# Split query tiles, 80-pair key choice, and GpSimd lower halves in a two-layer expert model step

**Profiler page.** The page is one execution under the profiler, slowest core; times in us unless marked ns, Lnnn a source line. Parts: engine busy times, 40 slices in busy tenths (PEclk is TensorE's granted clock), DMA queues, the critical chain, the costliest instruction groups (busy, mean ns, idle before and its releaser), DMA issues.

```text
span 2637.8 us, 54662 instructions
## 1 busy us (share of the span) xinstructions
PE 2579.1 (98%) x19336; PEld 2280.9 (86%) x19336; DVE 1788.1 (68%) x3581; ACT 1311.9 (50%) x2640; POOL 257.2 (10%) x359
## 2 busy tenths in 40 slices
PE   8988899999999999999999999999999999999998
PEld 6777689999998887877799999978999999888786
DVE  4735569968897555553677777738996889655554
ACT  1344224457776444443455555522446777544443
POOL 0035100000000100000013333310000000100000
PEclk9999999999999999999999999999999999999999
DMA  5321044554445656557013333323555444565653
GB/s 174 119 72 36 16 144 161 178 174 153 160 153 176 223 188 213 188 183 252 21 30 92 92 92 90 93 93 124 172 175 166 160 153 160 194 208 188 215 190 121
DMA packets 112868, 382.08 MB, mean 145 GB/s; under 512 B 17465, under 2 KB 21818, under 8 KB 112130
## 3 DMA queue, kind: packets, MB, share of 16 engines
q1 hardware_dynamic: 94706, 324.40, 37.1%
q0 software_dynamic: 17936, 54.67, 6.8%
HBM read 373.94 MB, written 5.06 MB: 144 GB/s over the span
## 4 chain that ended last, share of the span: by engine, by line
PE 91%; DVE 5%; issue 1%; ACT 1%; DMA 0%; DVEq 0%; POOL 0%; SPq 0%; ACTq 0%; POOLq 0%
PE ps L827 90%; DVE arena L1632 2%; DVE ring_lo L1632 1%; ACT arena L2430 1%; DVE arena L1636 1%; DVE arena L1761 1%; PE ps L1171 0%; PE ps L893 0%; PE ps L1176 0%; ACT L2430 0%; DVE arena L1647 0%; DMA cst<-in_consts 0%; DVE xbuf L1632 0%; ACT w_hi L2430 0%; DVE arena L1650 0%
## 5 line engine op out<-in xcount | busy, mean ns | idle before, releaser
L1632 DVE TENSOR_TENSOR ring_lo<-ring,w_hi 128x1024 fp32r<-128x1024 f32 x512 | 625.8, 1225 | 413.8 <-ACT w_hi L2430 409.0
L2430 ACT ACTIVATE arena<-ps 128x256 f32<-128x256 f32 (+24 forms) x995 | 411.1, 431 | 750.4 <-PE ps L827 689.0
L2430 ACT ACTIVATE w_hi<-ring 128x1024 fp32r<-128x1024 f32 x512 | 542.4, 1059 | 364.3 <-PE ps L827 353.8
L827 PE MATMUL ps<-x_hi,w_hi 128*128 128x264 f32 x2048 | 592.0, 289 | 2.9 <-DVE ring_lo L1632 2.9
L827 PE MATMUL ps<-x_hi,ring_lo 128*128 128x264 f32 x2048 | 581.7, 284 | 0.0
L827 PE MATMUL ps<-x_lo,w_hi 128*128 128x264 f32 x2048 | 581.7, 284 | 0.0
L827 PE MATMUL ps<-w_hi,h_lo 128*128 128x512 f32 x1024 | 406.5, 397 | 0.0
L827 PE MATMUL ps<-w_hi,h_hi 128*128 128x512 f32 x1024 | 403.8, 394 | 1.1 <-issue 1.1
L827 PE MATMUL ps<-ring_lo,h_hi 128*128 128x512 f32 x1024 | 401.0, 392 | 0.0
L827 PEld LDWEIGHTS ps<-x_hi,w_hi 128*128 128x128 f32 x2048 | 386.3, 189 | 4.3 <-issue 4.3
L827 PEld LDWEIGHTS ps<-x_lo,w_hi 128*128 128x128 f32 x2048 | 386.2, 189 | 0.0
(11 more groups left out here) (176 smaller groups left out, 2551.7 us busy)
## 6 DMA issues: line engine op xcount, KB each, us to landing
ring<-in_wstream SPq DMA_DIRECT2D x608, 512.0 KB, 3.3
arena<-in_cache_t POOLq DMA_DIRECT2D x128, 128.0 KB, 2.3
arena<-in_cache_n POOLq DMA_DIRECT2D x128, 128.0 KB, 2.3
arena<-in_mla_w POOLq DMA_DIRECT2D x1, 3072.0 KB, 10.3
arena<-in_state POOLq DMA_DIRECT2D x4, 512.0 KB, 4.0
out_wkv_s<-arena POOLq DMA_DIRECT2D x4, 512.0 KB, 4.6
arena<-in_cache_t SPq DMA_DIRECT2D x128, 16.0 KB, 1.8
arena<-in_consts SPq DMA_DIRECT2D x1, 1536.0 KB
```

The costliest lines, as they stand in the source:

```text
L827: return nc.tensor.matmul(out, lhsT, rhs, start=start, stop=stop, **kw)
L1632: return v.tensor_tensor(out, a, b, op)
L2430: return nc.scalar.activation(out, in_, func, **kw)
```

**Old kernel.**

| what | value |
|---|---|
| time, median of 3 runs | 2642.7 us (2641.64 to 2644.8) |
| span of the profiled execution | 2637.8 us |
| the three timed executions | 2642.7, 2644.8, 2641.64 us |
| TensorE busy (PE) | 2579.1 us, 98% of the span |
| VectorE busy (DVE) | 1788.1 us, 68% |
| ScalarE busy (ACT) | 1311.9 us, 50% |
| GpSimd busy (POOL) | 257.2 us, 10% |
| chain that ended last | PE 91%, DVE 5%, issue 1%, ACT 1% |
| granted TensorE clock | 9 tenths or more in all 40 slices |

**Reference program.**

```python
def block(xb):                                            # peer_ffn
    q = (xb @ w_q).reshape(PEER_BLOCK, PEER_HEADS, 2, PEER_D_KEY // 2)
    s = jnp.einsum('thcd,cnd->thcn', q, sub_keys)         # 8 heads x 2 lists x 128 keys
    s1, i1 = lax.top_k(s[:, :, 0], 16)
    s2, i2 = lax.top_k(s[:, :, 1], 16)
    cand_s = (s1[..., :, None] + s2[..., None, :]).reshape(PEER_BLOCK, PEER_HEADS, 256)
    cand_e = (i1[..., :, None] * 128 + i2[..., None, :]).reshape(PEER_BLOCK, PEER_HEADS, 256)
    top_s, top_pos = lax.top_k(cand_s, 16)
    experts = jnp.take_along_axis(cand_e, top_pos, axis=-1)
    gate = jax.nn.softmax(top_s, axis=-1)
    act = jax.nn.gelu(jnp.einsum('thkd,td->thk', u_tab[experts], xb))
    return jnp.einsum('thk,thkd->td', gate * act, v_tab[experts])
```

**Modification.**

- Query tiles 2 to 15 of each layer are split like expert tiles: ScalarE makes the upper half, GpSimd the lower one, TensorE 24 fp32r products in place of eight f32 products. Tiles 0 and 1 stay whole (`WHOLE = 2`).
- The lower halves of expert tiles 0 to 35 (`FIRST_LOW = 36`) of each layer are made by GpSimd, those from 36 on by VectorE as before. VectorE's choice of keys is no longer paced in between.
- Only 80 of the 256 sums of the two lists of 16 are formed (16 with the first key, 7x8 with the next seven, 8 more), and the best 16 are taken of those; the place in that list is turned back into two ranks.
- The one-hot choice of keys works on f16 with four tokens' columns interleaved and sums by folding in halves.
- ScalarE takes the exponentials of the gates at tile 21 (`EXP_AT`) and not at 28.

```diff
+WHOLE = 2
+FIRST_LOW = 36
-EXP_AT = 28
+EXP_AT = 21
+        query_upper = lambda g: upper_of(g + 2)
...
+            def query_lowers(layer):                       # GpSimd
+                for g in range(WHOLE, 16):
+                    n = TILES[f"wq{layer}"] + g
+                    w.next(qhi_ready)
+                    nc.gpsimd.tensor_tensor(lower_of(n), slot(n).rearrange("p c m -> p (c m)"),
+                                            query_upper(g).bitcast(F32), ALU.subtract).then_inc(qlo_ready, 1)
+                for e in range(FIRST_LOW):
+                    n = TILES[f"peer{layer}"] + e
+                    pool.wait_ge(hi_ready, 2 * P * layer + e + 1)
+                    nc.gpsimd.tensor_tensor(lower_of(n), slot(n).rearrange("p c m -> p (c m)"),
+                                            upper_of(e).bitcast(F32), ALU.subtract).then_inc(first_low, 1)
...
-                            last = mm(ps[:, g % 2, 0:T], wt[:, c, :], xn[:, c, :], c == 0, c == DC - 1)
+                        if g < WHOLE:
+                            for c in range(DC):
+                                if g == 0:
+                                    w.next(xn_part)
+                                last = mm(ps[:, g % 2, 0:T], wt[:, c, :], xn[:, c, :], c == 0, c == DC - 1)
+                        else:
+                            if g == WHOLE:
+                                pe.wait_ge(xlo_ready, layer + 1)
+                            w.next(qlo_ready)
+                            split = (query_upper(g), lower_of(first + g))
+                            for c in range(DC):
+                                for k, (i, j) in enumerate(PASSES):
+                                    last = mm(ps[:, g % 2, 0:T], split[i][:, c * P:(c + 1) * P], x_half[j][:, c, :],
+                                              c + k == 0, c == DC - 1 and k == 2)
...
-                    pe.wait_ge(lo_ready, lo0 + n + 1)
+                    if n < FIRST_LOW:
+                        w.next(first_low)
+                    else:
+                        pe.wait_ge(lo_ready, lo1 + n + 1)
...
+            def pair_sums(out, first, second, shape):
+                d = len(shape)
+                tt(out[..., 0:TOPK], first[..., 0:1].broadcast_to(shape + [TOPK]), second, ALU.add)
+                tt(out[..., TOPK:TOPK + 56].rearrange("p i (a b) -> p i a b" if d == 2 else "p (a b) -> p a b", b=8),
+                   first[..., 1:8].unsqueeze(d + 1).broadcast_to(shape + [7, 8]),
+                   second[..., 0:8].unsqueeze(d).broadcast_to(shape + [7, 8]), ALU.add)
+                return tt(out[..., TOPK + 56:CAND], first[..., 8:TOPK], second[..., 0:1].broadcast_to(shape + [8]), ALU.add)
...
-                    take(i, 0)
-                    own(take(i, 1))
+                    for n in (32, 16, 8):
+                        for k in range(2):
+                            last = fold(k, n)
+                        own(last)
...
-                split, work = [0], [0]
+                split, work = [FIRST_LOW], [0]
...
-                    if h == 5:
-                        pace(WHI * PACE)
-                    choose_head(h, pace if h >= 5 else no_pace)
+                    choose_head(h, no_pace)
-                choose_samples(pace)
-                gates(pace)
+                choose_samples(no_pace)
+                gates(no_pace)
                 pace(TURN_AT * PACE)
...
+                def query_half(g):                         # ScalarE
+                    n = first + g
+                    act.wait_ge(slot_in[n % RING], 16 * (n // RING + 1))
+                    fn(query_upper(g), slot(n).rearrange("p c m -> p (c m)")).then_inc(qhi_ready, 1)
+
+                for g in range(WHOLE, WHOLE + WHI):
+                    query_half(g)
                 for g in range(17):
                     if g < 16:
                         act.wait_ge(tile_used, first + g + 1)
+                        if WHOLE <= g < 16 - WHI:
+                            query_half(g + WHI)
```

More of the change, by code:

```diff
@@ L51 @@
 TOPK = 16
+CAND = TOPK + 7 * 8 + 8
 SR = PH * NS
@@ L371, in build @@
         i16u = A(2 * 16 * TOPK).bitcast(U32).rearrange("p (i g k) -> p i g k", i=2, g=16)
[L372 to L375, removed]
+        cand = A(2 * CAND, 2, CAND)
+        cand2 = A(2 * CAND, 2, CAND)
+        eqs = [A(PH * 128).bitcast(F16).rearrange("p (g n) -> p g n", n=64) for _ in range(2)]
+        tabs = [A(PH * 32).bitcast(F16).rearrange("p (h n u) -> p h n u", h=PH, u=4) for _ in range(2)]
+        abh = A(2 * P).bitcast(F16).rearrange("p (i k n) -> p i k n", i=2, k=2)
+        top_low = A(P)
         ts16 = A(2 * PH * TOPK, 2, PH, TOPK)
@@ L382, in build @@
         qb = [A(NP_), A(NP_)]
-        key_of = lambda i, k: i16f[:, i].rearrange("p (h two) k -> p h two k", two=2)[:, :, k, :
-                                                   ].unsqueeze(2).broadcast_to([P, PH, TOPK, TOPK])
-        eq_rows = lambda e: e.rearrange("p h (a b) -> p h a b", a=TOPK)
         assert top[0] <= FIXED, (top[0], FIXED)
@@ L395, in build @@
         i16sf = A(2 * TOPK, 2, TOPK)[0:SR]
-        cands = A(256)[0:SR]
-        cands2 = A(256)[0:SR]
+        cands = A(CAND)[0:SR]
+        cands2 = A(CAND)[0:SR]
+        lows = A(TOPK)[0:SR]
         eqss = [A(256, TOPK, TOPK)[0:SR] for _ in range(2)]
@@ L533, in build @@
         q_copied = sem("q_copied")
+        qhi_ready = sem("qhi_ready")
+        qlo_ready = sem("qlo_ready")
+        first_low = sem("first_low")
         s_copied = sem("s_copied")
@@ L764, in sample_experts @@
                     output_rows(t)
+            query_lowers(0)
             sample_experts(0)
@@ L798, in _ @@
                 page_rows(n)
+            query_lowers(1)
             sample_experts(1)
@@ L905, in peer @@
                             fill(5, 1)
-                        for c in range(DC):
-                            if g == 0:
-                                w.next(xn_part)
-                            last = mm(ps[:, g % 2, 0:T], wt[:, c, :], xn[:, c, :], c == 0, c == DC - 1)
+                        if g < WHOLE:
[12 more added lines that the diff above has]
+                                              c + k == 0, c == DC - 1 and k == 2)
                         last.then_inc(tile_used, 1)
@@ L944, in experts @@
                 u0 = TILES[f"peer{layer}"]
-                lo0, s0, h0 = 2 * P * layer, NSETS * layer, P * layer
+                lo1, s0, h0 = (2 * P - FIRST_LOW) * layer - FIRST_LOW, NSETS * layer, P * layer
                 parts = lambda e: (upper_of(e), lower_of(u0 + e))
-                pe.wait_ge(xlo_ready, layer + 1)
                 marks[layer] = list(taken)
@@ L973, in outputs @@
                 def outputs(n, it=0):
-                    pe.wait_ge(lo_ready, it * 15 + (lo0 + P + n + 1))
+                    pe.wait_ge(lo_ready, it * 15 + (lo1 + P + n + 1))
                     pe.wait_ge(h_ready, it * 15 + (h0 + n + 1))
@@ L1714, in choose_head @@
                        for i in range(2) for k in range(2)], pace)
[L1715 to L1721, removed]
+                first, second = v16[:, :, 2 * h], v16[:, :, 2 * h + 1]
+                own(pair_sums(cand, first, second, [P, 2]))
+                pace(400)
                 top16([(ts16[:, i, h], posu[:, i, h], cand[:, i], cand2[:, i]) for i in range(2)], pace)
@@ L1726, in choose_samples, with places @@
                 top16([(v16s[:, k], i16su[:, k], Ss[:, k], Ss2[:, k]) for k in range(2)], pace)
-                shape = [SR, TOPK, TOPK]
-                own(tt(cands.rearrange("p (a b) -> p a b", a=TOPK), v16s[:, 0].unsqueeze(2).broadcast_to(shape),
-                       v16s[:, 1].unsqueeze(1).broadcast_to(shape), ALU.add))
+                own(pair_sums(cands, v16s[:, 0], v16s[:, 1], [SR]))
                 pace(400)
                 top16([(ts16s, posus, cands, cands2)], pace)
+            def places(a, b, part):
+                own(v.scalar_tensor_tensor(part, a, 9.0, b, ALU.is_ge, ALU.mult))
+                own(tt(b, b, part, ALU.subtract))
+                own(v.scalar_tensor_tensor(part, a, -1.0, part, ALU.add, ALU.add))
+                v.tensor_scalar(a, a, 1.0, 8.0, ALU.is_equal, ALU.mult)
+                own(v.tensor_scalar(part, part, 0.0, None, ALU.max))
+                own(tt(b, b, a, ALU.add))
+                return v.tensor_copy(a, part)
             def gates(pace):
                 for i in range(2):
-                    v.tensor_copy(i16f[:, i], i16u[:, i])
                     best, pos = ts16[:, i], posu[:, i].rearrange("p h k -> p (h k)")
@@ L1739, in gates @@
                     tt(best, best, smax[:, i].broadcast_to([P, PH, TOPK]), ALU.subtract).then_inc(gate_in, 1)
-                    v.tensor_scalar(abu[:, i, 0, :], pos, 4, None, ALU.logical_shift_right)
-                    own(v.tensor_scalar(abu[:, i, 1, :], pos, 15, None, ALU.bitwise_and))
+                    v.tensor_scalar(abu[:, i, 0, :], pos, 3, None, ALU.logical_shift_right)
```

(54 more changed lines are left out.)

**Estimate beforehand.** TensorE was taken to set the pace where the change acts. From 2642.7 us, 20.7 us for split query tiles and 3.0 us for VectorE's relief were subtracted and 5 us of stalls added: about 2624 us, range 2616 to 2640 us.

**Outcome.** About level: a run takes 0.33% more time than it did.

The changed kernel took 2652.8 us (median of 6 runs, 2649.95 to 2653.52) against 2643.6 us for the kernel before, run beside it: a ratio of 1.0033, with a 95% interval of 1.0022 to 1.0043. It became slower, by 0.33%, and 2624 us had been forecast.

A forecast was written before the change was run, and what follows sets the result against it.

The forecast's parts named there:

- A split query tile saves 0.74 us, 20.7 us in all.: Query stage, TensorE: a tile takes 3.27 us instead of 4.01 us; fourteen tiles in each of two layers give 20.7 us.
- The first split tile also came later than allowed: Query stage: the first split query tile was expected to wait for its lower half, about 1 us per layer.
- VectorE's choice and its lower halves are mostly off the path, so that at most 3 us change there.: First expert tiles: TensorE idled only 1.6 and 1.4 us, so cheaper choice and 72 moved halves return at most 3.0 us.
- GpSimd keeps up, with 2.36 us per subtraction.: Lower halves on GpSimd: 2.36 us each, below 2.82 us per expert tile and 3.27 us per query tile.
- An extra stall of 1 to 2 us per layer around the exponentials.: ScalarE's exponentials and table loads delay upper half, then GpSimd's 2.36 us subtraction: 1 to 2 us stall per layer.
- The strongest way to slower: VectorE and GpSimd hold each other up, 2685 us.: Both full: 3.6 us per subtraction costs 66 us over both layers, about 2685 us; slower by over 0.2% given 0.09.

**Why the prediction was wrong.**

The main cause of the slower time is that VectorE was held up by GpSimd. While one of GpSimd's 2.4 us subtractions was in flight, VectorE's instructions with two inputs from SBUF (the memory in which the tiles lie), and its casts, copies and some scalar operations, did not finish until it ended: one 128x128 subtraction took 2.55 us where it takes 0.29 us undisturbed. The choice of keys has many such instructions, short ones and each depending on the one before, and VectorE was busy with it for 60.1 us more in layer 0 (172.8 against 112.7 us without GpSimd's work). The lower half of expert tile 36 is the first that VectorE makes, after the whole choice; it came 9.6 us late in layer 0 and 9.0 us late in layer 1. With GpSimd's subtractions cut to 8 of 1024 columns, and all instructions of VectorE and products of TensorE alike in number and shape, the kernel (whose result lacks those lower halves) took 2619.0 us against 2652.8 us, VectorE's 128x2048 f16 operations fell from a mean of 2033 to 1223 ns and its 128x128 subtractions from 1381 to 292 ns, and both waits were gone.

- *A split query tile saves 0.74 us, 20.7 us in all.* Right in kind, a little too large. The tile went from 4.01 to about 3.36 us, 0.65 us less, which is 18 us over 28 tiles. Its 24 products took 3.00 us until the key products began, and not 2.82 us, and the key products 0.36 us and not 0.45 us. The 2.82 us came from a count of 85 products in 10 us, which includes some that straddle the window's edges: 82 begin in those 10 us. The first split tile also came later than allowed, 9.7 us after the stage's first product against 7.7 us before, 2 us per layer and not 1. The stage gained 7.0 us per layer.
- *VectorE's choice and its lower halves are mostly off the path, so that at most 3 us change there.* This is the step that failed: what changed there was not 3 us saved but 10.9 us lost in layer 0. It took VectorE's durations from a kernel in which GpSimd was idle at that time, and asked only how much TensorE would gain if VectorE had less to do. It didn't ask how late VectorE could become. In the kernel before, lower halves were made in between, so that a long choice delayed nothing; now the first 36 don't need VectorE, but the 37th waits for the whole choice. The stretch from expert tile 0 to tile 51, where the choices are needed, went from 150.8 to 161.7 us: TensorE was idle for 10.4 us against 1.4 us before and busy for 1.9 us more, most of it in sixteen products at the slower clock after the long wait (3.56 us, where sixteen take 1.9 us at full clock).
- *GpSimd keeps up, with 2.36 us per subtraction.* Right in the main: the mean was 2.55 us on expert tiles and 2.49 us on query tiles, and TensorE waited 3.1 us for it in the whole kernel.
- *An extra stall of 1 to 2 us per layer around the exponentials.* It was 0.8 us, all that TensorE waited for GpSimd on the expert tiles of a layer.
- *The strongest way to slower: VectorE and GpSimd hold each other up, 2685 us.* The right mechanism with the wrong loser. It was priced as a slower GpSimd, 0.8 us for each tile. GpSimd lost little (2.55 us on average); VectorE lost a large part of 2.4 us again and again, and this cost TensorE little until one deadline. A slower kernel was given a chance of 9%, although the 2.36 us had been read, as the prediction itself says, beside a VectorE that was only half busy.

The sums of the query stage and the expert stretch of layer 0 agree with this: 216.1 us before (65.3 + 150.8), 219.9 us after (58.3 + 161.7, rounded), 205.3 us with GpSimd's subtractions cut (57.1 + 148.2). Cutting GpSimd's subtractions thus gave back 14.6 us. Of these, 1.6 us are TensorE's own waits for GpSimd; the other 13 us are an estimate of what the hold cost, more than the 10.8 us by which that kernel's sum is below the sum before. With GpSimd on the query tiles alone, all lower halves of expert tiles on VectorE and closer pacing, the sum was 208.0 us and the kernel took 2624.2 us, a gain of 0.66%.

What stays open: the runs show which instructions are held and for how long, not by which part of the memory's ports; the changed kernel was not tried with another number of tiles for GpSimd; and the new choice alone was not tried with closer pacing.

**What to carry to other kernels.**

Before work is moved from VectorE to GpSimd, look at what VectorE will run beside it: here two-input operations, casts and copies waited behind a GpSimd instruction in flight, up to 2.55 us in place of 0.29 us, and a chain of short dependent ones paid for nearly every GpSimd instruction anew, while searches and reductions ran on. When an engine is said to be off the path, work out the first deadline that it has to meet after the change, with its durations under the new company and not those of the old trace. A pacing counter in columns has to be set anew when wide instructions are replaced by many narrow ones: with GpSimd on the query tiles alone, a raised counter took the kernel from 2641.0 to 2624.2 us. The new choice alone, paced without that, made the kernel 0.69% slower with no lower halves on GpSimd.

**What the runs showed of the hardware.**

- The hold is in full and not in part: a cast of 64x32 elements took 2375 ns beside GpSimd and 173 ns without it, a 128x128 subtraction up to 2.55 us against 0.29 us. The Trainium skill, "SBUF — State Buffer", section "Who interferes with whom", says that whichever starts first has the shared ports for its whole instruction; for VectorE behind GpSimd the timelines agree: a cast begun at 448.96 us, after a GpSimd subtraction that ended at 451.20 us had begun, ended at 451.35 us.
- The index search on 128x128 took 286 ns beside GpSimd and 285 ns without it, a 128x128 reduction 288 and 286 ns.
- GpSimd's subtractions had a mean of 2.42 us from 412 to 479 us, where VectorE ran searches and short chains. Where VectorE ran its wide f16 operations, from 479 to 509 us, their mean was 2.86 us. This suggests that GpSimd is held too, though TensorE waited for it there for only 0.8 us; no run tests it.
- In TensorE's idle wait of 9.6 us its granted clock fell to 0.50, the 1.2 GHz level, and it was still there when the products went on: sixteen of them took 3.56 us, 0.22 us each, against 0.12 us at 1.00. The first of the two costs, the wait, brought the second with it.
